# Moving the preparation of attention into the input projection of a hybrid block

### What does this kernel compute?

```python
def _mla_project(p, g_qa, w_qb, g_kva, w_kvb, g_q, g_k, cos, sin):
    cq, ckv, kr = jnp.split(p, [MLA_Q_RANK, MLA_Q_RANK + MLA_KV_RANK], axis=-1)
    q = (_rmsnorm(cq, g_qa) @ w_qb).reshape(b, n, MLA_HEADS, MLA_NOPE + MLA_ROPE)      # 4 heads of 64+32
    kv = (_rmsnorm(ckv, g_kva) @ w_kvb).reshape(b, n, MLA_HEADS, MLA_NOPE + MLA_V)
    k_nope, v = jnp.split(kv, [MLA_NOPE], axis=-1)
    k = jnp.concatenate([k_nope, jnp.broadcast_to(kr[:, :, None, :], ...)], axis=-1)
    q, k = _rmsnorm(q, g_q), _rmsnorm(k, g_k)
    if cos is not None:                                                               # latent tokens only
        q = concatenate([q[..., :MLA_NOPE], _apply_rope(q[..., MLA_NOPE:], cos, sin)])
        k = concatenate([k[..., :MLA_NOPE], _apply_rope(k[..., MLA_NOPE:], cos, sin)])
    return q, k, v
# neighbourhood: q, k = _rmsnorm(q, g_q), _rmsnorm(k, g_k) over 4 heads of 64
# differential:  q, k = rmsnorm over 8 half heads of 32, then rope on latent tokens
# scan:          _rmsnorm(y * silu(z), g_norm)
```

### Which lines change?

The latent products become 18 small operations (per tile: transposes, query product, key-value product), two after each of the jobs 7 to 15, in one PSUM bank. ScalarE empties all of them and squares the heads; VectorE reduces and scales them between the scan's steps. The latent keys and queries, and then the other keys, are transposed after jobs 23 to 35 (layer 0) or 23 to 29 (layer 1). Only the neighbourhood and differential queries are transposed after the last job. `nd_norm` takes the norms of keys and of queries apart. Gains are applied partly as a per-partition scale while the transposes are copied out, and GpSimd's part of the norms goes away. Queries and z get a buffer of their own, which the scan uses before; so the first query job's evacuation waits for the scan's last state. The loads of the small latent weights, the near bias and the output weights move to fit the buffers.

```diff
+        QCH = 5
+        Q_AT = 3 * NT
+        MOPS = 3 * NT
+        M_RED = {2: 0, 3: 1, 5: 2, 6: 3, 8: 4, 9: 5}
+        M_SQRT_AT = {SCAN_AT + 6: 0, SCAN_AT + 10: 1}
+        def m_ops(k):
+            return [2 * (k - SCAN_AT), 2 * (k - SCAN_AT) + 1] if SCAN_AT <= k < SCAN_AT + MOPS // 2 else []
+        KT_JOB = [{24 + q: [2 * q, 2 * q + 1] for q in range(6)}, {23 + q: [2 * q, 2 * q + 1] for q in range(5)}]
+        KT_JOB[0].update({30 + q: [KTN[0][2] + q] for q in range(NT)})
+        KT_JOB[1].update({28 + q: [KTN[1][2] + 3 * q + x for x in range(3)] for q in range(2)})
+        NDK_SQ, NDK_SQRT, NDQ_SQ, NDQ_SQRT = [22, 22], [25, 25], [29, 27], [32, 29]
...
# TensorE, inside in_proj, after each job
+                        for o in m_ops(k)[0:1]:
+                            latent_op(L, o)
                         if SCAN_AT <= k <= SCAN_AT + 2 * NT:
                             scan_step(L, k - SCAN_AT)
+                        for o in m_ops(k)[1:2]:
+                            latent_op(L, o)
+                        for n in KT_JOB[L].get(k, []):
+                            key_transposes(L, n)
...
+            def latent_op(L, o):
+                t, part = o // 3, o % 3
+                if o == 0:
+                    pe.wait_ge(S("stats_done"), L + 1)
+                    pe.wait_ge(S("cum_in"), L + 1)
+                if MOPS * L + o:
+                    pe.wait_ge(S("lat_ev"), MOPS * L + o)
...
# TensorE, after in_proj
-                mla_prep(L)
-                key_transposes(L)
+                for n in range(KTN[L][3], KTN[L][4]):
+                    key_transposes(L, n)
...
# ScalarE, inside in_proj, job by job
+                    if k == Q_AT:
+                        seg_exp(L, Q_AT - SCAN_AT)
+                        act.wait_ge(S("st_ps"), 2 * NT * (L + 1))
                     act.wait_ge(S("pj_ps"), PJ0[L] + k + 1)
...
+                    for o in m_ops(k)[0:1]:
+                        latent_evac(L, o)
+                    if SCAN_AT <= k < SCAN_AT + 2 * NT and k != Q_AT:
+                        seg_exp(L, k - SCAN_AT)
+                    for o in m_ops(k)[1:2]:
+                        latent_evac(L, o)
...
+                    for n in KT_JOB[L].get(k, []):
+                        key_evac(L, n)
+                    stats(L, k)
...
# VectorE: after each scan step latent_heads(L, i); after the scan
-                stats(L)
-                mla_prep(L)
+                nd_norm(L, 0)
+                nd_norm(L, 1)
+                for n in range(KTN[L][3] + 1, KTN[L][4], 2):
+                    key_evac(L, n)
...
+            def nd_norm(L, q):
+                dve.wait_ge(S("sq_stats"), 3 * L + 2 + q)
...
+                dve.wait_ge(S("sqrt_s"), 3 * L + 2 + q)
+                link(dve.reciprocal(r, r))
+                if q:
+                    dve.tensor_scalar(r[:, :, 0:4], r[:, :, 0:4], HD ** -0.5, None, mul)
+                    link(dve.tensor_scalar(r[:, :, 4:12], r[:, :, 4:12], DQK ** -0.5, None, mul))
+                link(dve.tensor_tensor(vd, vd, over(r[:, :, 4:12], DQK), mul))
+                link(dve.tensor_tensor(vd, vd, gain("diff_g_q" if q else "diff_g_k", nt, 8), mul))
+                link(rotate(vd[:, CT - t0:], nds, 8))
+                dve.tensor_tensor(vn, vn, over(r[:, :, 0:4], HD), mul).then_inc(S("nq_norm" if q else "nk_norm"), 1)
```

More of the change, by code:

```diff
@@ L44 @@
 NA0, MLA0, DIF0, Z0, XBC0, DT0, N_IN = 0, 768, 1184, 1952, 2208, 2976, 2984
-PM, PDT, PNK, PNV, PDK, PDV, PNQ, PDQ, PZ, PW = 0, 416, 424, 680, 936, 1192, 1448, 1704, 1960, 2216
+PM, PDT, PNK, PNV, PDK, PDV, PMQ, PMK, PW = 0, 416, 424, 680, 936, 1192, 1448, 1832, 2216
+PT_B, PSQ = (1448, 1704), 1960
+GQ_NA, GQ_DIF, GQ_Z, GQ_W = 0, 256, 512, 768
 XBC = DT0 - XBC0
@@ L119 @@
 COL_C = COL_W + LAYERS * XM * 6
-COLS_W = COL_C + 2 * DC
+COL_N = COL_C + 2 * DC
+COLS_W = COL_N + LAYERS * 4
 LAM_INIT = [0.8 - 0.6 * math.exp(-0.3 * layer) for layer in range(LAYERS)]
@@ L205, in build @@
         zt = sb("zeros_t", 128)
-        cc = cols[:, COL_C:COLS_W]
+        cc = cols[:, COL_C:COL_N]
         ss = sb("ss", NT * 26)
@@ L241, in build @@
         qTm = ar(A_F + 4 * N, 4 * N).rearrange("p (h n) -> p h n", h=4)
-        qTn = ar(A_E + 2048, 4 * N).rearrange("p (h n) -> p h n", h=4)
-        kTn = ar(A_E + 2048 + 4 * N, 4 * N).rearrange("p (h n) -> p h n", h=4)
-        prob_at = [A_F + 8 * N + q * N for q in range(4)] + [A_E, A_E + N]
+        kTn = ar(A_E, 4 * N).rearrange("p (h n) -> p h n", h=4)
+        qTn = ar(A_E + 4096, 4 * N).rearrange("p (h n) -> p h n", h=4)
+        prob_at = [A_F + 8 * N + q * N for q in range(4)] + [A_E + 4 * N, A_E + 4096 + 4 * N]
+        gq = ar(A_D, NT * GQ_W).rearrange("p (t d) -> p t d", t=NT)
         xB = ar(A_F + F_XB, NT * 512).rearrange("p (t d) -> p t d", t=NT)
@@ L307, in build @@
               ("t", PDK, 512, [(0, DIF0 + 256, 512)], False),
-              ("t", PNQ, 256, [(0, NA0, 256)], True),
-              ("t", PDQ, 256, [(0, DIF0, 256)], True),
-              ("t", PZ, 256, [(0, Z0, 256)], True)]
+              ("t", GQ_NA, 256, [(0, NA0, 256)], True),
+              ("t", GQ_DIF, 256, [(0, DIF0, 256)], True),
+              ("t", GQ_Z, 256, [(0, Z0, 256)], True)]
+        QCH = 5
         NCH = len(CH)
@@ L383, in prob @@
             return ar(a, w)
-        PT_AT = [[PNK, PDK], [PNQ, PDQ]]
+        PT_AT = [[PNK, PDK], list(PT_B)]
         def probT(u, k):
@@ L416, in od_evacs, with near_blocks @@
             return (last + 2 - par) // 2
+        def near_blocks(kind, t, v, b):
+            if t < CT:
+                return [(v[:, 0:2, t * P:(t + 1) * P], PS[:, b, 0:2 * P].rearrange("p (q n) -> p q n", q=2))]
+            r0 = 2 * (t - CT)
+            return [(bc(v[:, 0, CTX + at + r0:CTX + at + r0 + 1], (N, 2), (1, 2), (8, w)),
+                     bc(PS[:, b, c0:c0 + 1], (P, 2), (GRID, 2), (1, w)))
+                    for c0, w, at in (((8, GRID - 8, 0), (0, 8, SEQ - 64)) if kind == 3 else ((0, GRID, 0),))]
         def fin_dst(L, f):
@@ L425, in build @@
         KT0 = [0, len(KT[0])]
+        KTN = [[sum(1 for kind, _ in KT[L] if kind < q) for q in range(5)] for L in range(LAYERS)]
+        KT_JOB = [{24 + q: [2 * q, 2 * q + 1] for q in range(6)}, {23 + q: [2 * q, 2 * q + 1] for q in range(5)}]
+        KT_JOB[0].update({30 + q: [KTN[0][2] + q] for q in range(NT)})
+        KT_JOB[1].update({28 + q: [KTN[1][2] + 3 * q + x for x in range(3)] for q in range(2)})
+        NDK_SQ, NDK_SQRT, NDQ_SQ, NDQ_SQRT = [22, 22], [25, 25], [29, 27], [32, 29]
         FIN = [[(half, i) for half in range(2) for i in range(0, len(out_tiles(L)), 2)] for L in range(LAYERS)]
@@ L490, in build, with cT, sq_m, ncol @@
         rs = ar(A_F + 3264, N)
[L491 to L494, removed]
+        wqb = ar(A_D, 768)
+        wkvb = ar(A_D + XW, 512)
         sca = A_F + F_KM
         scs = A_F + F_KM + 3328
+        nds = A_F + 8 * N
+        def cT(t):
+            return ar(scs + 384 * (t % 2), 384).rearrange("p (c n) -> p c n", c=3)
+        def sq_m(t):
+            return ar(scs + 768 + 768 * (t % 2), 768)
+        def ncol(L, kind, n=P):
+            return cols[0:n, COL_N + 4 * L + kind:COL_N + 4 * L + kind + 1]
         def att_cols(kind, u, k=0, n=4):
@@ L504, in ratio_cols @@
             return att[:, 48 + 2 * (u % 4):48 + 2 * (u % 4) + n]
-        sq_dif = p[:, :, PZ:PZ + GW]
-        sq_scan = ar(A_D + 2048, NT * GW).rearrange("p (t d) -> p t d", t=NT)
+        sq_dif = ar(A_D + 2048, NT * GW).rearrange("p (t d) -> p t d", t=NT)
+        sq_scan = p[:, :, PSQ:PSQ + GW]
         near4 = ar(A_D, HEADS * 2 * NEAR).rearrange("p (h q n) -> p h q n", h=HEADS, q=2)
-        wo_at = [A_E + 2048 + c * D for c in range(6)] + [A_D, A_D + D]
+        wo_at = [A_E + c * D for c in range(3)] + [A_E + 4096 + c * D for c in range(3)] + [A_D, A_D + D]
         def wo(c, m):
@@ L681, in _ @@
                     win_load(L, j)
+                    if j == 3:
+                        sp.wait_ge(S("xb_ps"), NT * (L + 1))
+                        sp.dma_start(wqb.rearrange("p (k n) -> p k n", k=2),
+                                     io["mla_w_qb"][L].rearrange("(k p) n -> p k n", p=P)).then_inc(S("wmla_in"), 16)
+                        sp.dma_start(wkvb, io["mla_w_kvb"][L]).then_inc(S("wmla_in"), 16)
                     if j == 5:
@@ L714, in _ @@
                 wov = io["w_out"][L].rearrange("(k p) n -> p k n", p=P)
-                sp.dma_start(ar(wo_at[0], 6 * D).rearrange("p (k n) -> p k n", k=6), wov[:, 0:6, :]).then_inc(S("wo_in"), 16)
-                sp.dma_start(ar(wo_at[6], 2 * D).rearrange("p (k n) -> p k n", k=2), wov[:, 6:8, :]).then_inc(S("wo_in"), 16)
+                for c0, c1 in ((0, 3), (3, 6), (6, 8)):
+                    sp.dma_start(ar(wo_at[c0], (c1 - c0) * D).rearrange("p (k n) -> p k n", k=c1 - c0), wov[:, c0:c1, :]
+                                 ).then_inc(S("wo_in"), 16)
                 if L == 0:
@@ L894, in xb_transposes @@
```

(183 more changed lines are left out.)

124 lines of the change are left out of this document (9 added, 115 removed).

### Where does the old version spend its time?

One profiled execution on the slowest core, in us unless ns is written; L12 is line 12 of the kernel. 1 busy time (PEld: TensorE's weight loads), 2 busy tenths in 40 slices (PEclk: granted clock), 3 DMA queues, 4 the chain that ended last, 5 costly groups with the idle time before them and its releaser, 6 DMA issues.

```text
span 2186.5 us, 35854 instructions
## 1 busy us (share of the span) xinstructions
PE 1855.6 (85%) x15501; PEld 1131.0 (52%) x15501; DVE 826.2 (38%) x1665; ACT 546.8 (25%) x1137; POOL 119.7 (5%) x82
## 2 busy tenths in 40 slices
PE   5999998589889849999995699997599884999873
PEld 3555677356555335555552354575366533555432
DVE  3333545678921331111104442356778224111003
ACT  2212112457610411111110323112467221111100
POOL 0000003100010000000001000002100000000001
PEclk9999999799999959999997799998799996999986
DMA  9621011910150847789996121110000246999963
GB/s 367 216 89 39 30 31 63 290 42 1 60 198 13 294 175 272 280 296 337 389 337 241 31 71 39 30 50 30 0 1 1 78 154 216 341 386 384 386 226 125
DMA packets 198557, 361.34 MB, mean 165 GB/s; under 512 B 12184, under 2 KB 74144, under 8 KB 198144
## 3 DMA queue, kind: packets, MB, share of 16 engines
q1 hardware_dynamic: 175664, 316.29, 40.4%
q0 software_dynamic: 6736, 23.99, 3.4%
q10 hardware_dynamic: 16000, 18.75, 2.4%
HBM read 318.24 MB, written 40.77 MB: 164 GB/s over the span
## 4 chain that ended last, share of the span: by engine, by line
PE 69%; DVE 15%; DMA 6%; ACT 5%; SPq 3%; issue 2%; ACTq 0%; POOL 0%; DVEq 0%; POOLq 0%
PE ps L1202 13%; PE ps L870 13%; PE ps L1225 7%; PE ps L1125 6%; PE ps L855 6%; PE ps L968 4%; PE ps L1002 3%; PE ps L1027 2%; PE ps L839 2%; PE ps L819 2%; SPq L745 2%; PE ps L1262 1%; ACT arena L1491 1%; PE ps L1183 1%; DMA arena<-in_moe_w_up 1%
## 5 line engine op out<-in xcount | busy, mean ns | idle before, releaser
L1202 PE MATMUL ps<-arena 128*32 128x256 f32 x6080 | 355.0, 387 | 13.5 <-DMA arena<-in_moe_w_up 12.1
L870 PE MATMUL ps<-arena 128*128 128x256 f32 (+2 forms) x1056 | 352.5, 493 | 12.9 <-ACT arena L1393 11.9
L1202 PEld LDWEIGHTS ps<-arena 128*32 128x32 f32 x6080 | 203.4, 112 | 148.2 <-issue 22.5
L870 PEld LDWEIGHTS ps<-arena 128*128 128x128 f32 x1056 | 202.9, 195 | 142.1 <-issue 114.2
L2222 DVE TENSOR_TENSOR arena<-ps,arena 128x128 f32<-128x128 f32 x95 | 27.7, 291 | 498.0 <-ACT arena L1587 498.0
L1225 PE MATMUL ps<-arena 128*32 128x256 f32 x3040 | 183.3, 382 | 2.0 <-DVE arena L2228 1.8
L1125 PE MATMUL ps<-arena 128*128 128x512 f32 (+1 forms) x384 | 138.8, 522 | 2.0 <-DVE arena L1946 2.0
L855 PE MATMUL ps<-arena 128*128 128x256 f32 (+1 forms) x384 | 130.1, 498 | 11.8 <-ACT arena L1371 11.6
L968 PE MATMUL ps<-arena 32*128 32x256 f32 (+5 forms) x528 | 125.4, 496 | 6.1 <-ACT arena L1491 2.8
L1491 ACT ACTIVATE arena<-ps,att_small 128x768 f32<-128x768 f32 (+2 forms) x160 | 123.1, 772 | 16.3 <-DVE att_small L1865 14.2
L1225 PEld LDWEIGHTS ps<-arena 128*32 128x32 f32 x3040 | 89.8, 109 | 62.8 <-DVE arena L2228 2.1
(11 more groups left out here) (335 smaller groups left out, 2074.0 us busy)
## 6 DMA issues: line engine op xcount, KB each, us to landing
arena<-in_moe_w_gate SPq DMA_DIRECT2D x32, 2048.0 KB, 14.8
arena<-in_moe_w_up SPq DMA_DIRECT2D x32, 2048.0 KB, 21.3
arena<-in_moe_w_down SPq DMA_DIRECT2D x32, 2048.0 KB, 14.0
arena<-in_w_mod SPq DMA_DIRECT2D x24, 2048.0 KB, 17.3
y_rows<-zeros_t SPq DMA_DIRECT2D x2, 9216.0 KB, 51.9
arena<-in_w_in SPq DMA_DIRECT2D x6, 2048.0 KB, 7.9
arena<-in_w_in SPq DMA_DIRECT2D x8, 1024.0 KB, 5.7
y_rows<-arena ACTq DMA_DIRECT2D x76, 96.0 KB, 6.9
```

Of the source, the lines that this page charges most:

```text
L870: last = pe.matmul(PS[:, 4 + k % 2, 0:ch[2]], aT[:, c, t * P:(t + 1) * P], wbuf[:, j % 2, c, 0:ch[2]], start=(c == 0), stop=(c == DC - 1))
L1202: last = pe.matmul(PS[32 * q:32 * q + 32, 2 + g % 2, 0:2 * P], xT(k % 2)[:, a:a + SUB], gate_up_cols(r, c, q), start=(c == 0), stop=(c == ...
```

### What were the times without the change?

| quantity | value |
|---|---|
| median of three runs | 2190.45 us |
| profiled execution, its own time | 2188.34 us |
| span of its profile | 2186.5 us |
| TensorE busy (matmul) | 1855.6 us, 85% |
| VectorE busy | 826.2 us, 38% |
| ScalarE busy | 546.8 us, 25% |
| GpSimd busy | 119.7 us, 5% |
| mean granted TensorE clock | 0.924 |
| chain that ended last | 69% TensorE, 15% VectorE, 6% DMA, 5% ScalarE |

### What was expected?

TensorE bounds the scan, then waits on attention's serial preparation. Gains of 68.5 - 30 - 5 = 34 us (layer 0) and 70.8 - 27 - 9 = 35 (layer 1), less 5 for handover, give 64 us less: 2127 us, between 2105 and 2155.

### Faster or slower?

The edit saved 3.1% of the run time.

| | before | after |
|---|---|---|
| median of four runs | 2192.17 us | 2123.23 us |
| profiled span | 2186.5 us | 2121.7 us |
| TensorE busy | 1855.6 us | 1842.4 us |
| VectorE busy | 826.2 us | 790.6 us |
| ScalarE busy | 546.8 us | 575.3 us |

The kernel became 69 us faster: ratio 0.9694 (95% interval 0.9658 to 0.9729). The profiled executions of the two kernels differ by 64.8 us. A few executions run about 2% longer at a lower clock, and the ratios leave them out.

The account below looks back on a forecast made before the run.

Parts of the forecast that it names:

- 34 and 35, less 5 for the handover: Gain forecast in us for layers 0 and 1, less stalls where the scan hands over to the query jobs.
- Nothing of attention runs for 61.6 and 65.8 us behind the projection: Projection end to first score product, layers 0 and 1; with held jobs, 68.5 and 70.8 us to win from.
- The moved work costs TensorE one for one: Latent products and key and query transposes, moved into the job stream, cost 30 us in layer 0, 27 in layer 1.
- VectorE's idle time takes the norms: In each 10 us scan step VectorE idles 5.2 us; a reduction and one multiplication of three tiles fit there.
- 5 and 9 us stay exposed after the last job: End of query norm and last transposes: 5 us in layer 0, 9 in layer 1 behind the last projection job.
- The later stages should only shift: All stages after the changed stretch should keep their times and merely start earlier; no gain or loss forecast there.
- The way to the slower side: Delayed decay exponentials lengthen each of 24 scan steps by over 3 us: 76 us lost, about 2202 us; slower 0.04.

### Why was the prediction right?

The prediction said 64 us less, 2127 us; measured were 69 us less, 2123.23. The main cause is that the preparation of attention no longer stands alone between the last projection job and the first scores. That stretch fell from 61.6 to 6.7 us in layer 0 and from 65.8 to 17.1 in layer 1. With the same instructions on VectorE and GpSimd as after the change, but both norms back behind the last job, the kernel took 2204.59 us; with only the neighbourhood and differential norm back there, 2164.64. So the order alone moves the time by 81 us: 41 for that norm, and 40 for the latent norm and its transposes.

The 81 are 12 more than the gain, so this is not a return to the kernel before. One reason, which no run took apart, is that the kernel before had the neighbourhood and differential norm earlier than behind the last job: its squares began at 347.41 us, ahead of the last six jobs. In that kernel TensorE waited for that norm 6.91 us at a held job and 3.27 among the latent products (4.98 and 7.00 in layer 1); for the latent norm it waited 10.21 and 8.22 us (10.21 and 12.29 in layer 1). The larger part of the waits that the change removed was the latent norm's. With the waits came a lower clock: of the 64.8 us between the profiled executions, 51.6 are TensorE's idle time, and 13.2 are the same TensorE instructions at a higher mean granted clock (0.924 before, 0.934 after).

The total came closer than its terms. At the first scores the lead was 40.4 us in layer 0 and 32.0 in layer 1, where 34 and 35, less 5 for the handover, were forecast; then the later stages took back 7.6 us in the profiled executions, where nothing was expected. That these errors nearly cancel is luck.

Point by point:

- *Nothing of attention runs for 61.6 and 65.8 us behind the projection; with the held jobs 68.5 and 70.8 us are to be won from.* Right. The holds of 6.91 and 4.98 us are gone too. What the buffer of the queries costs in their place is 0.47 us in each layer, where the first query job's evacuation waits for the last state of the scan. The prediction took off 5 us for this handover: too much, by 4.
- *The moved work costs TensorE one for one, 30 us in layer 0 and 27 in layer 1.* Right in kind, a little too high. The scan stretch of layer 0 grew from 113.5 to 130.1 us, 16.6 nearly all for the latent products, and the transposes of the latent keys and queries and of the other keys add 7.9 (six times 0.87, six times 0.44, the last of them just behind the last job): 24.5 us. The estimate also held the six query transposes that stay at the end. In layer 1 the two parts are 17.5 and about 7. The whole job stream grew by only 15 us in layer 0, since the hold of 6.91 us is gone and the four jobs behind it, which had taken 16.32 us where the 12 ahead of it took 3.47 each, now run at the full clock.
- *VectorE's idle time takes the norms.* Right, and with room: with the reductions beside the scan and the jobs repeated, 29.9 us more of VectorE work, the kernel took 2126.08 us, no difference that the runs resolve.
- *5 and 9 us stay exposed after the last job.* Near in layer 0 (6.7), too little in layer 1: 17.1. The mis-sized term is the query norm of layer 1. ScalarE takes its root in the last job, behind three copies of transposed keys; VectorE gets it at 1494.96 us, six microseconds after its own sums were ready, and then works for 8.4 us while TensorE waits 9.54. VectorE's timeline of the kernel after:

```profile
1494.96 0.46 DVE L1908 RECIPROCAL ss<-ss 128x48 f32<-128x48 f32 x1 [6.39 <-ACT ss L1559]
```

- *The later stages should only shift.* Not quite. A lead of 40.4 us at the first scores of layer 0 was 35.1 at the first transposed probabilities. Of the 5.3 us, 3.4 are the first 20 score products at a lower clock (4.95 and 4.54 us instead of 3.25 and 2.85; granted clock 0.74 in that stretch, 1.00 before), and 2.1 a longer wait for the first exponentials (2.29 instead of 0.19); a later wait was 0.2 shorter. The chain of waits of the kernel after shows where that wait comes from:

```profile
397.03 1.28 ACT L1477
398.31 0.01 issue
398.32 1.48 ACT arena L1477
...
399.82 1.28 ACT L1564
...
401.12 0.21 ACT sc L1564
...
401.35 2.06 DVE sc L1936
...
404.35 1.03 ACT arena L1573 x4
```

  The gate's silu (L1477) with a table load, then another load for the exponentials, then the scalar of differential attention, now stand between the last transpose and the first softmax. Before, the silu ran at 421.85 us while TensorE waited for the latent norm anyway. What was hidden in a wait comes to light when the wait goes. The scalar (L1936) is slow as well: 2.06 us, where the kernel before took 0.16. It ends as a GpSimd operation beside it does, 399.96 + 3.43 = 403.39, which the silu had released; no run moved that operation away. The two lines, of the kernel after and of the kernel before:

```profile
399.96 3.43 POOL L2398 TENSOR_TENSOR arena<-arena 128x1536 f32<-128x1536 f32 x1 [399.03 <-ACT arena L1477]
```

```profile
439.11 0.16 DVE L1850 TENSOR_TENSOR sc<-sc 128x1 f32<-128x1 f32 x1 [0.27 <-ACT sc L1482]
```

  In layer 1 the first 20 score products took 9.95 us instead of 6.69. Between the output projection and the next layer another 5 us of lead went (36.8 to 31.6), and in the last layer's experts 4 came back (61.1 at its output projection, 64.8 at the end); the cause of both stays open.
- *The way to the slower side, scan steps longer by more than 3 us.* It did not come: with latent work the steps of layer 0 grew from 10.0 us to between 11.2 and 12.1, without a wait on TensorE but 2.07 us ahead of the first, and the short first steps of layer 1 by up to 2.6, with waits of 0.3 to 0.9 us in them.

Not seen in the prediction: GpSimd's multiplications had slowed VectorE in the kernel before. That kernel, with them started only after VectorE's part, took 2177.25 us, ratio 0.993 (0.9907 to 0.9952). This part of the old stretch was removable by one wait; in the changed kernel it is gone with GpSimd's share of the norm. The two gains overlap and can't be added.

### What carries over to other kernels?

Where the busiest engine waits for a serial chain behind a stage, look for a stretch just ahead of it in which that engine is full and the others are not, and lay the chain there: what counts is the order, since the same VectorE work took the kernel 81 us longer behind the last job. Count the moved work of the full engine at full price and the others' at nothing, then look for what stays behind the last job: the last norm in the chain, and small work that had been hidden in the wait.

### What did the runs show of the hardware?

VectorE multiplications of 128x1536 took 1.76 us apart from GpSimd's and 4.2 to 5.0 us beside GpSimd operations that took 4.3 to 5.0; apart from VectorE's these took 2.8 to 3.4. Both engines lose. The Trainium skill, page "SBUF — State Buffer", section "Who interferes with whom", says that a VectorE instruction with two SBUF inputs contends with a GpSimd instruction that reads SBUF; the trace agrees: an operation with two SBUF inputs took 4.32 us beside GpSimd and 1.75 apart from it.

The clock gave part of the gain and then took a little back. From 198 us to the first scores of layer 0, TensorE was busy 207.8 us at a mean granted clock of 0.93 before and 196.9 us at 0.99 after, for the same matmuls; its idle time there fell from 32.8 to 3.3 us. In layer 1, from the first job to the first scores, it was busy 226.8 us at 0.92 before and 218.8 at 0.97 after. So 19 of the 72 us of lead at the first scores come with the clock. The windows view of the kernel after has the busy us of PE, PEld, DVE, ACT and POOL, the granted clock, the DMA share and GB/s; here with TensorE full, and behind the last job of layer 1, where it waited 9.54 us:

```profile
328.40:391.40 63.00, 62.92 (x326) 55.63 (x327) 38.03 (x47) 25.11 (x45) 0.00 (x0) 1.00 0.06 17
...
1494.00:1508.80 14.80, 3.98 (x17) 3.04 (x17) 10.36 (x19) 3.95 (x10) 0.00 (x0) 0.65 0.00 1
```

With TensorE full the clock was granted whole, 2.4 GHz; after the idle 9.54 us of layer 1 the mean was 0.65, and eight transposes took 1.97 us instead of 1.04, which is the 1.2 GHz level. The first 20 score products then took 9.95 us where they had taken 6.69 before the change; in layer 0, where the granted clock from 398.1 to 411 us was 0.74, the first 12 took 4.95 instead of 3.25.

A table load of ScalarE cost 1.28 us and the next instruction followed 0.01 us later in the chain above. The Trainium skill, page "ScalarE: Activation LUTs", section "What ACT_TABLE_LOAD costs", gives the same load and adds a drain of about 1380 ns, some 2.66 us in all; that drain does not show in these rows.
